# The last four and first four units of every sub-layer in two passes of 272 tokens

## The diff under test

The last four units of a sub-layer are computed for tokens 0 to 271 (four half units, with PSUM banks of their own), then for tokens 272 to 543. Norm, gate, addition and the sum of squares of x for the first half are ordered beside the second pass. The first four units of the next sub-layer are split in the same way: the second half's norm, gate, addition, sum of squares and scaling are ordered beside and behind the first pass. The sums of ones now stand among the units in TensorE's program (`y_sum`, `x_sums`), the four roundings of the next weights among ScalarE's steps (`ahead`), and all four slots are held through both passes. The same weights are multiplied with the same tokens; the number of matmuls is the same, while most vector and scalar operations of these stretches become two of half the length. The output is stored in two halves. Some semaphores are merged, and one load and one weight rounding are moved.

```diff
-GROUPS = ((0, TP), (TP, T))
+HALF = (slice(0, HT), slice(HT, T))
+GROUPS = {None: ((0, TP, 0), (TP, T, 1)), 0: ((0, HT, 0),), 1: ((HT, TP, 0), (TP, T, 1))}
+LATE = KD // 2
+LATE_BANK = (0, 2, 6, 4)
+Y_SQUARES, Y_ADDED, X_SQUARES = KD + LATE, KD + LATE - 2, 2 * KD
...
-            sp.wait_ge(x_ready, KD * LAYERS * SUBS)
-            sp.dma_start(io["y_t"].rearrange("(k p) t -> p k t", p=P), x[:]).then_inc(out_stored, 16)
-            sp.wait_ge(out_stored, 16)
+            for b in range(2):
+                sp.wait_ge(x_ready, 2 * KD * (LAYERS * SUBS - 1) + KD * (b + 1))
+                sp.dma_start(io["y_t"].rearrange("(k p) t -> p k t", p=P)[:, :, HALF[b]], x[:, :, HALF[b]])\
+                    .then_inc(out_stored, 16)
...
+            def half_products(c, j, b, k, hi, lo):
+                w = slice(k * P, (k + 1) * P)
+                for i, (a, m) in enumerate(((w_hi, hi), (w_hi, lo), (w_lo, hi))):
+                    mm = pe.matmul(psum[:, LATE_BANK[j] + b, 0:HT], a[:, c % SLOTS, w], m[:, k, HALF[b]],
+                                   start=(k == 0 and i == 0), stop=(k == KD - 1 and i == 2))
+                return mm
+            def y_sum(i, b):
+                pe.wait_ge(ysq_added, Y_ADDED * i + (KD - 1 if b == 0 else Y_ADDED))
+                pe.matmul(psum[:, 4 + b, 0:HT], ones[:], tmp[:, 0, HALF[b]], start=True, stop=False)
+                pe.wait_ge(ysq_ready, Y_SQUARES * i + KD + LATE * b)
+                pe.matmul(psum[:, 4 + b, 0:HT], ones[:], sq[:, (KD - 1) % 2, HALF[b]], start=False, stop=True)\
+                    .then_inc(y_sq_total, 1)
+            def x_sums(n, b, tiles):
+                for k in tiles:
+                    pe.wait_ge(xsq_ready, X_SQUARES * n + KD * b + k + 1)
+                    pe.matmul(psum[:, 4 + b, 0:HT], ones[:], sq[:, k % 2, HALF[b]], start=(k == 0), stop=(k == KD - 1))\
+                        .then_inc(xsq_summed, 1)
+            def late_units(c0, hi, lo, i, more=True):
+                for u in range(2):
+                    pe.wait_ge(bank_free[u], c0 // 2 + 1)
+                for j in range(LATE):
+                    pe.wait_ge(w_split, c0 + j + 1)
+                    for k in range(KD):
+                        mm = half_products(c0 + j, j, 0, k, hi, lo)
+                    mm.then_inc(half_done, 1)
+                for j in range(LATE):
+                    for k in range(KD):
+                        mm = half_products(c0 + j, j, 1, k, hi, lo)
+                    mm.then_inc(unit_done, 1)
+                    if j == 0:
+                        y_sum(i, 0)
+                    if j >= 2 and more:
+                        x_sums(i + 1, 0, range(LATE * (j - 2), LATE * (j - 1)))
+                y_sum(i, 1)
+            def early_units(n0, n):
+                c0, lag = 2 * n0, KD // 2
                 for b in range(2):
+                    if b:
+                        for u in range(2):
+                            pe.wait_ge(bank_free[u], n0 + 1)
+                    pe.wait_ge(w_split, c0 + 2)
+                    for step in range(KD + lag):
+                        for j in range(2):
+                            k = step - lag * j
+                            if not 0 <= k < KD:
+                                continue
+                            if j == 0:
+                                pe.wait_ge(h_ready, 2 * KD * n + KD * b + k + 1)
+                            mm = half_products(c0 + j, j, b, k, h_hi, h_lo)
+                            if k == KD - 1 and b:
+                                mm.then_inc(unit_done, 1)
+                    for j in range(2, LATE):
+                        pe.wait_ge(w_split, c0 + j + 1)
+                        for k in range(KD):
+                            mm = half_products(c0 + j, j, b, k, h_hi, h_lo)
+                        if b:
+                            mm.then_inc(unit_done, 1)
+                        elif n:
+                            x_sums(n, 1, range(LATE * (j - 2), LATE * (j - 1)))
...
+                early_units(n0, n_pre)
...
+                with pe.Fori(0, KD // 2) as j:
+                    gate_up(first + 2 * j, n0 % 2)
+                    gate_up(first + 2 * j + 1, (n0 + 1) % 2)
+                downs(KB - 1, first, (KD - LATE) // 2)
+                late_units(2 * (n0 + FFN_PAIRS) - LATE, hid_hi, hid_lo, n_pre, f < 3)
...
+            def root(b, to):
+                act.activation(lnv[:, HALF[b]], psum[:, 4 + b, 0:HT], ACT.Ln, bias=eps_col[:], scale=1.0 / D).then_inc(ln_done, 1)
+                lns[0] += 1
+                act.wait_ge(ln_done, lns[0])
+                act.activation(rstd[:, HALF[b]], lnv[:, HALF[b]], ACT.Exp, scale=-0.5).then_inc(to, 1)
+            def y_root(i, b):
+                act.wait_ge(y_sq_total, 2 * i + b + 1)
+                root(b, y_rstd)
+            def x_root(n, b):
+                act.wait_ge(xsq_summed, X_SQUARES * n + KD * (b + 1))
+                root(b, x_rstd)
+            def y_square(i, k, b=None):
+                first = KD // 2 + 2 if b == 1 else 2
+                if k >= first:
+                    act.wait_ge(ysq_added, Y_ADDED * i + (k + 2 if b == 1 else k - 1))
+                cols = slice(0, T) if b is None else HALF[b]
+                act.activation(sq[:, k % 2, cols], y[:, k, cols], ACT.Square).then_inc(ysq_ready, 1)
+            def y_gate(i, k, b=None):
+                act.wait_ge(ysq_ready, Y_SQUARES * i + k + 1 + (LATE if b == 1 else 0))
+                for a, z_, g in GROUPS[b]:
+                    op = act.activation(y[:, k, a:z_], y[:, k, a:z_], ACT.Copy, scale=gate_out[:, i, k, g:g + 1])
+                op.then_inc(y_gated, 1)
+            def x_squares(n, b, tiles):
+                for k in tiles:
+                    if n:
+                        act.wait_ge(x_ready, 2 * KD * (n - 1) + KD * b + k + 1)
+                    if k >= 2:
+                        act.wait_ge(xsq_summed, X_SQUARES * n + KD * b + k - 1)
+                    act.activation(sq[:, k % 2, HALF[b]], x[:, k, HALF[b]], ACT.Square).then_inc(xsq_ready, 1)
+            def modulate(n, b, tiles):
+                for k in tiles:
+                    at = 2 * KD * n + KD * b + k
+                    act.wait_ge(scaled, at + 1)
+                    if k >= 2:
+                        act.wait_ge(h_ready, at - 1)
+                    for to in (h32[:, k % 2], h_hi[:, k])[:2 - k % 2]:
+                        for a, z_, g in GROUPS[b]:
+                            op = act.activation(to[:, a:z_], tmp[:, k % 2, a:z_], ACT.Identity,
+                                                scale=scale_in[:, n, k, g:g + 1], bias=mod[:, (n * 3) * KD + k, g:g + 1])
+                    op.then_inc(h32_ready, 1)
+            def between(i, c0, more=True):
+                pair = c0 // 2
+                def late(k, b):
+                    if b == 0:
+                        act.wait_ge(y_half, LATE * i + k - LATE + 1)
+                    else:
+                        act.wait_ge(bank_free[k % 2], pair + k // 2 + 2)
+                    y_square(i, k, b)
+                    y_gate(i, k, b)
+                def ahead(c):
+                    round_weight(c0 + KD + c)
+                act.wait_ge(cond_ready, 2 * i + 2)
+                for k in range(LATE):
+                    round_weight(c0 + k + AHEAD)
+                    act.wait_ge(bank_free[k % 2], pair + k // 2 + 2)
+                    y_square(i, k)
+                    if k:
+                        y_gate(i, k - 1)
+                y_gate(i, LATE - 1)
+                for k in range(LATE, KD):
+                    if k == KD - 1:
                         act.preload_act_table_set(LN_EXP)
+                    late(k, 0)
+                    if k == LATE:
+                        round_weight(c0 + KD - 1)
+                y_root(i, 0)
+                late(LATE, 1)
+                if more:
+                    x_squares(i + 1, 0, range(0, 2))
+                late(LATE + 1, 1)
+                if more:
+                    x_squares(i + 1, 0, range(2, 5))
+                late(LATE + 2, 1)
+                if more:
+                    x_squares(i + 1, 0, range(5, KD))
+                    ahead(0)
+                late(LATE + 3, 1)
+                if more:
+                    ahead(1)
+                    x_root(i + 1, 0)
+                y_root(i, 1)
+                if more:
+                    modulate(i + 1, 0, range(LATE))
+                    ahead(2)
+                    modulate(i + 1, 0, range(LATE, KD))
+                    ahead(3)
+                    x_squares(i + 1, 1, range(KD))
+                    x_root(i + 1, 1)
+                    modulate(i + 1, 1, range(KD))
...
+            def normalise(n, b):
+                dve.wait_ge(x_rstd, 2 * n + b + 1)
+                cols = HALF[b]
                 for k in range(KD + 1):
+                    at = 2 * KD * n + KD * b + k
                     if k < KD:
+                        if k >= 2:
```

(173 more changed lines are left out.)

126 lines of the change are left out of this document (46 added, 80 removed).

## What the kernel has to compute

```python
def rms_norm(x, g):
    y = x * lax.rsqrt(jnp.mean(x * x, axis=-1, keepdims=True) + EPS)
    return y * g

def modulate(x, g, shift, scale):
    return rms_norm(x, g) * (1.0 + scale) + shift

def add_branch(x, y, g, gate, weight):
    return x + weight * gate * rms_norm(y, g)

def swiglu(h, w_gate, w_up, w_down):
    return (jax.nn.silu(h @ w_gate) * (h @ w_up)) @ w_down

for l in range(2):
    x = ffn_sublayer(x, ...)      # h = modulate(x); y = swiglu(h); x = add_branch(x, y)
    h = modulate(x, ...)
    y = mixer_ab(h) if l == 0 else mixer_gdn(h)   # input product, attention or delta rule, output product
    x = add_branch(x, y, ...)
    x = ffn_sublayer(x, ...)
```

## Where the time went without the edit

| | before |
|---|---|
| time, median of 3 | 3550.89 us (3547.25 to 3553.8) |
| profiled execution, its time / its span | 3562.24 us / 3560.4 us |
| PE, DVE, ACT, POOL busy | 94%, 41%, 29%, 33% |
| granted TensorE clock, mean of the span | 0.969 of full speed |
| same, 2927 to 2951 us (sub-layer 5 to 6) | 0.87 |
| PE idle for h_lo at the first pair (L672) | 40.9 us in 16 waits |
| PE idle for squares at the sums of ones (L693) | 22.8 us in 21 waits |
| rounding of a weight, ACT L1149 | 1057 ns each |
| low part of a weight, POOL L556 | 2417 ns each |
| store of the output, from issue to landing | 7.0 us |

### Its profile

One profiled execution on the slowest core, in us unless ns is written; L12 is line 12 of the kernel. 1 busy time (PEld: TensorE's weight loads), 2 busy tenths in 40 slices (PEclk: granted clock), 3 DMA queues, 4 the chain that ended last, 5 costly groups with the idle time before them and its releaser, 6 DMA issues. The chain is left out here.

```text
span 3560.4 us, 62056 instructions
## 1 busy us (share of the span) xinstructions
PE 3360.8 (94%) x25728; PEld 3224.9 (91%) x25728; DVE 1460.0 (41%) x2491; ACT 1031.8 (29%) x1565; POOL 1188.9 (33%) x570
## 2 busy tenths in 40 slices
PE   7999999899898999999999999899798989999997
PEld 5999999788588999998899999899788888999997
DVE  6543534475735342334422212357466453111113
ACT  4122222533534122223312222443322143222122
POOL 2434334224532344333334433233200022433332
PEclk9999999999889999999999999999899999999998
DMA  6443433254113343342233323222300012222222
GB/s 223 147 154 125 170 131 134 66 128 133 43 44 124 117 148 122 120 142 94 89 95 106 103 92 112 68 72 78 68 1 1 1 60 66 86 86 89 88 83 72
DMA packets 114278, 345.51 MB, mean 97 GB/s; under 512 B 22881, under 2 KB 26465, under 8 KB 113881
## 3 DMA queue, kind: packets, MB, share of 16 engines
q1 hardware_dynamic: 71776, 257.20, 23.1%
q10 hardware_dynamic: 42362, 86.33, 7.7%
HBM read 334.70 MB, written 8.79 MB: 96 GB/s over the span
## 5 line engine op out<-in xcount | busy, mean ns | idle before, releaser
L556 POOL TENSOR_TENSOR w_lo<-raw,w_hi 128x1024 fp32r<-128x1024 f32 x456 | 1102.1, 2417 | 2233.2 <-ACT w_hi L1149 2233.2
L649 PE MATMUL psum<-h_hi,w_hi 128*128 128x272 f32 x5120 | 1486.4, 290 | 6.9 <-ACT spare L1519 4.3
L649 PE MATMUL psum<-h_hi,w_lo 128*128 128x272 f32 x5120 | 1482.3, 290 | 0.0
L649 PE MATMUL psum<-h_lo,w_hi 128*128 128x272 f32 x5120 | 1475.3, 288 | 0.0
L649 PEld LDWEIGHTS psum<-h_hi,w_hi 128*128 128x128 f32 x5120 | 964.6, 188 | 16.3 <-issue 16.2
L649 PEld LDWEIGHTS psum<-h_lo,w_hi 128*128 128x128 f32 x5120 | 966.0, 189 | 0.2 <-issue 0.2
L649 PEld LDWEIGHTS psum<-h_hi,w_lo 128*128 128x128 f32 x5120 | 964.0, 188 | 0.0
L1149 ACT ACTIVATE w_hi<-raw 128x1024 fp32r<-128x1024 f32 x464 | 490.3, 1057 | 843.6 <-DMA raw<-in_w_stream 834.4
L649 PE MATMUL psum<-hid_hi,w_hi 128*128 128x272 f32 x2048 | 593.4, 290 | 0.0
L649 PE MATMUL psum<-hid_hi,w_lo 128*128 128x272 f32 x2048 | 592.7, 289 | 0.0
L649 PE MATMUL psum<-hid_lo,w_hi 128*128 128x272 f32 x2048 | 589.6, 288 | 0.0
(11 more groups left out here) (278 smaller groups left out, 2749.5 us busy)
## 6 DMA issues: line engine op xcount, KB each, us to landing
raw<-in_w_stream SPq DMA_DIRECT2D x464, 512.0 KB, 3.6
arena<-in_ada_wt ACTq DMA_DIRECT2D x128, 512.0 KB, 3.6
arena<-in_ada_wt SPq DMA_DIRECT2D x10, 512.0 KB, 13.7
spare<-in_ada_nat SPq DMA_DIRECT2D x8, 384.0 KB, 13.0
x<-in_x_t SPq DMA_DIRECT2D x1, 2176.0 KB, 12.9
out_y_t<-x SPq DMA_DIRECT2D x1, 2176.0 KB, 7.0
arena<-rel_spread ACTq DMA_DIRECT2D x4, 512.0 KB, 9.2
arena<-fox_rows ACTq DMA_DIRECT2D x2, 1024.0 KB, 6.7
```

The costliest lines, as they stand in the source:

```text
L556: pool.tensor_tensor(w_lo[:, s], raw[:, s], w_hi[:, s].bitcast(F32), ALU.subtract).then_inc(w_split, 1)
L649: mm = pe.matmul(psum[:, 2 * u + b, 0:HT], a[:, slot, w], m[:, k, t], start=(k == 0 and i == 0), stop=(k == KD - 1 and i == 2))
```

## A guess before measuring

The chain of VectorE, ScalarE and sums of ones was taken to set the time between sub-layers; sums, pacing and shorter waits replace the idle time, the end saves 6 to 8 us: 3547 us, range 3522 to 3568.

## On the chip

The kernel now needs 0.56% more time.

With the change the kernel took 3572.7 us (median of 4, 3566.78 to 3576.24), before 3551.76 us (median of 4 on record with it): a ratio of 1.0056, 95% interval 1.0043 to 1.0069. It is slower by 15 to 25 us, and above the range of the forecast. The profiled execution after took 3566.78 us, its span 3565.0 us, with the mean granted clock at 0.969.

What follows compares the result with a forecast made beforehand.

Steps and rivals of the forecast that it cites:

- The idle time turns into sums, waits and pacing: Between sub-layers: about 29 us a place beyond products becomes 28 to 30 us, worth nothing within 4 us a place.
- The step that failed: Chain between sub-layers: a half VectorE operation estimated at 0.43 us instead of 0.72, with no hold-up by GpSimd in the sum.
- the way to a slower kernel: Between sub-layers: GpSimd's 2.4 us low parts hold VectorE's casts and TensorE's clock dips; 3 us a place, 3562 us; slower 0.29.
- the casts: VectorE's casts in the chain between sub-layers, claimed to be held up by GpSimd's 2.4 us low parts of the next weights.
- Halves that are not half as long: Chain between sub-layers: part of each operation is fixed; VectorE 0.72 us becomes 0.43, two-part scaling 1.10 us becomes 0.5 to 0.85.
- the rival that came too: Between sub-layers: TensorE's clock dips again in short waits; with held casts 3 us more a place, 3562 us; slower 0.29.
- The start stays: Start of the kernel: claimed unchanged by the change, with no gain or loss given.
- The end gains 6 to 8 us: After the last unit: eight additions of half the length and half a store save 6 to 8 us.
- the 4 us a place: Between sub-layers: the forecast's own error on each place's cost, within which the change was called worth nothing.

## Review

### Why the prediction was wrong

In short: the forecast was 3547 us, no change, with a range up to 3568 us, and the kernel took 3572.7. The change does take away the idle stretch of 24.3 us between two sub-layers, but what it puts in its place costs as much, and GpSimd's work on the next weights, which now falls into the chain, makes a place 2.9 us longer than before (a place: the last four units of one sub-layer and the first four of the next, with all that lies between; their products alone take 48.4 us). GpSimd makes the low part of each weight, and while it does so VectorE's operations are held up. That hold-up is the main cause of the loss: without the low parts of the first four weights of each sub-layer the five places took 388.7 us together, with them 404.7, and before the change 390.4; the kernel went from 3572.7 to 3557.45 us, its ratio to the kernel before from 1.0056 to 1.0008.

- **The idle time turns into sums, waits and pacing of about the same size: right.** The forecast put what a place costs beyond its products at 28 to 30 us, where it had been about 29. Without the hold-up by GpSimd it measured 77.7 - 48.4 = 29.3 us on average. That it comes so close is in part luck, since matmuls at a lowered clock, for which the sum had no term, are in the 29.3 (see below). The sums of squares of x are the largest of the three parts that were tried: before, each sum of a tile waited for the addition in front of it while TensorE had nothing else to do; now TensorE stops its units for them. With six of eight tiles left out of these sums a place fell from 80.9 to 74.4 us on average, and the kernel took 3527.64 us, 0.9941 of the time before. That kernel leaves out work which the kernel before does, so it is not shown that the change would pay with the sums placed elsewhere.
- **The step that failed: VectorE's operations were summed at their length alone.** The forecast took 0.43 us for a half operation, and runs show 0.43 to 0.44 us where GpSimd is idle. The hold-up by GpSimd stood at nothing in its sum. But all four weight slots are held through both passes, so the roundings of the next four weights now stand in the middle of ScalarE's chain, and GpSimd's 2.4 us operations behind them start just when VectorE makes h. Before, GpSimd was idle for the whole of that chain (idle time in brackets):

```profile
2965.54 2.39 POOL L556 TENSOR_TENSOR w_lo<-raw,w_hi 128x1024 fp32r<-128x1024 f32 x1 [37.52 <-ACT w_hi L1149]
```

  Two multiplications that take 0.79 us took 2.51 us, an h_lo operation of 0.44 us took 1.84 us, each ending just behind GpSimd's own end. The forecast named this as the way to a slower kernel, at 3 us a place together with dips of TensorE's clock; without the low parts a place fell by 3.2 us, so the size fits in part by luck, and it should have been in the sum. The forecast blamed the casts. In the place traced no cast falls beside GpSimd: those held are additions, subtractions and multiplications with both inputs in SBUF, and a copy out of PSUM beside them was not held. At the start of the kernel a cast was held as well (2.44 us instead of 0.30).
- **Which operations are held.** The Trainium skill, "GPSIMD Engine Reference", section 1 (Specifications), has GpSimd's SBUF interfaces shared with VectorE, with contention for VectorE's instructions in a 2-port perf mode or with two SBUF inputs. The trace agrees for two inputs: 2.51 against 0.79 us for such operations, 0.44 us for the copy from PSUM. No run here shows in which mode the cast ran.
- **Halves that are not half as long: right.** The forecast put a half operation of VectorE at 0.43 us and a scaling of ScalarE at 0.5 to 0.85. Operations of 544 columns at 0.72 us became two of 0.43; a scaling took 0.60 us in the first half and 0.88 in the second, which has two groups of tokens. Scaling the second half in one piece of 0.60 us took 1.9 us off a place (kernel 3563.75 us). "VectorE: DVE Perf Modes" of the Trainium skill, in its section on the TRN2 errata, gives (N + 151)/0.96 ns for an fp32 addition of two tensors of N columns. The estimate by it is 0.44 us at 272 columns and 0.72 at 544, and the trace agrees with both.
- **The clock: a part of the rival that came too, and was not tried alone.** After 5.71 us of idle time the first early matmuls start 0.227 us apart instead of 0.126, at a granted clock of 0.50, the lower of TensorE's two levels (1.2 and 2.4 GHz). They go on so for some 6 us, from 2952.35 to 2958.41, in which they no longer wait for h; that is at most 2.7 us in the place into sub-layer 6, and in its second early pass 12 more such matmuls make 1.2 us. Over the five places the gaps of 0.2 to 0.3 us between the starts of two products of weights, less 0.126 each, add up to 7.9 us before, 20.8 with the change and 19.2 without the low parts. So up to 13 us of the change's cost could lie here, and at most 1.6 of the 16.1 us that the low parts cost; how much of it is on the path is not shown. The granted clock of the three stretches of that place (the late pass with the wait behind it, the first early pass with its wait, the second early pass) is the seventh number of each row, behind the stretch's length and the busy times of TensorE's matmuls and weight loads, VectorE, ScalarE and GpSimd (counts in brackets); the fourth row is the 6 us alone:

```profile
2910.00:2946.50 36.50, 30.53 (x216) 28.02 (x216) 18.63 (x36) 21.75 (x46) 8.06 (x4) 0.98 0.23 72
2946.50:2974.10 27.60, 21.76 (x112) 18.84 (x112) 17.18 (x37) 13.32 (x27) 4.88 (x2) 0.75 0.00 1
2974.10:2991.30 17.20, 16.32 (x97) 15.07 (x98) 8.19 (x20) 12.25 (x24) 2.67 (x2) 0.76 0.28 89
2952.35:2958.40 6.05, 6.05 (x26) 6.05 (x27) 5.68 (x10) 2.94 (x5) 2.37 (x1) 0.50 0.00 0
```

- **"The start stays": wrong by 2.3 us.** Four weights are rounded before the first scaling instead of three (1.06 us each), and the first early matmul starts at 48.4 us instead of 47.1. The rest fits the same hold-up: behind the four roundings GpSimd makes four low parts in a row until 52.94 us (before, three until 49.18), the cast named above stands beside them, and TensorE waits 4.23 us for the second tile of h where it waited 2.13. No run changed this part.

```profile
42.79 10.15 POOL L572 TENSOR_TENSOR w_lo<-raw,w_hi 128x1024 fp32r<-128x1024 f32 x4 [42.34 <-ACT w_hi L1218]
50.66 2.44 DVE L1869 CAST h_hi<-arena 128x272 fp32r<-128x272 f32 x1
```

- **Not foreseen:** each late pass begins about 1 us late, 5.2 us in all. The profile lists these waits as issue, but the kernel has a wait there: `late_units` first waits for both pairs of PSUM banks (`bank_free`), and the second pair is free only when VectorE has taken the last full unit out of it. In the trace that unit ends at 2909.07 us, VectorE has taken it out at 2909.83, and the first late matmul starts at 2909.93; all six late passes start 0.10 us behind the end of this operation. No run left the wait out.

```profile
2909.10 0.72 DVE L1910 COPY arena<-psum 128x544 f32<-128x544 f32 x1 [4.41 <-PE psum L666]
```

- **The end gains 6 to 8 us: right.** From the start of the last four units to the end of the span it went from 48.1 to 40.1 us.

Added up, places +14.3, start +2.3, late starts +5.2, end -8.0 give about +14 us, against 15 to 25 us by the interval of the timed runs. The places alone, at 32.5 us beyond their products, are within the 4 us a place by which the forecast allowed itself to be off; the start and the late passes, 7.5 us for which it had no term, add what carried the kernel past the range. What is left of the difference could lie in the delta-rule stage, whose length varied by 11 us among profiled runs with the granted clock; that stays open. The experiments' kernel times agree with their traces within the 5 to 8 us of their intervals. Places and start together fell by 15 us without the low parts, by 38 us with the shortened sums and by 54 us with both; the ratios' differences, times the 3554 us of the kernel before, give 17, 41 and 48 us.

### What to carry to other kernels

Work that is moved out of an idle stretch into a busy engine's program is no longer free: price what used to hide there (here the sums of ones) at its full length on the engine that it now interrupts. When a chain of short operations is laid beside another stream, look at which other engine works beside it and at what moment that engine's long operations start; a background operation of 2.4 us in the wrong moment undid the balance here. Halving operations to overlap them costs the fixed part of each twice, so count the chain again with measured half operations before counting on the overlap.

### What the runs showed of the hardware

- A VectorE operation with two SBUF inputs that starts while GpSimd runs a 128x1024 subtraction waits for nearly all that is left of it: 1.82, 1.84 and 2.49 us for operations of 0.43 to 0.44 us. A cast of 0.30 us took 2.44 us so.
- A VectorE operation that reads PSUM is not held: the additions of 128x544 with one input from PSUM took 0.71 to 0.72 us, though 119 of 128 in the trace after began while GpSimd was at such a subtraction.
- TensorE's granted clock was 1.00 from 2937.0 to 2940.8 us, then TensorE was idle for 5.71 us, and from 2946.5 to 2958.4 us it was 0.50; the products then started 0.227 us apart instead of 0.126.
- The delta-rule stage, which none of these kernels changes, took 551 to 562 us in the profiled runs; its middle part had a granted clock of 0.91 in the longer of the two traces compared and 0.96 in the shorter. A difference of 0.3% between single traces of this kernel says little unless that stage is left out.
